# Moving the last third of a group normalisation ahead of a projection tile in a two-layer hybrid trunk

## The edit

On TensorE mean(4) and mean(5) now stand behind tile 0, with blocks 6 and 7 of tile 1 between them and var(4) and var(5), and blocks 4 and 5 of tile 1 behind those; tile 2 is projected in one piece. On ScalarE the squares of units 4 and 5 stand ahead of the first tile's sum of squares. On VectorE centre(4), centre(5) and then leave(0) stand ahead of finish(2) and finish(3). The variance, root and finish of units 4 and 5 stay behind leave(1).

```diff
@@ TensorE
                     project(0, [4, 5])
-                    project(1, [6, 7, 4, 5])
                     mean(4)
                     mean(5)
-                    project(2, [0, 1, 2, 3, 6, 7])
+                    project(1, [6, 7])
                     var(4)
                     var(5)
-                    project(2, [4, 5])
-                    for t in ORD[3:]:
+                    project(1, [4, 5])
+                    for t in ORD[2:]:
@@ ScalarE
                     for u in (2, 3):
                         root(u)
+                    for u in (4, 5):
+                        square(u)
                     for i, t in enumerate(ORD):
...
                         if i == 1:
-                            for u in (4, 5):
-                                square(u)
                             for u in (4, 5):
                                 root(u)
@@ VectorE
                     variance(2)
                     variance(3)
+                    centre(4)
+                    centre(5)
+                    leave(0)
                     finish(2)
                     finish(3)
-                    leave(0)
                     for i in range(1, 9):
...
                         if i == 1:
-                            centre(4)
-                            centre(5)
                             variance(4)
                             variance(5)
                             finish(4)
```

## The program it belongs to

```python
mu = jnp.mean(o, axis=-1, keepdims=True)
var = jnp.mean(jnp.square(o - mu), axis=-1, keepdims=True)
on = ((o - mu) * lax.rsqrt(var + GN_EPS)).reshape(B, L, RWKV_W)
on = on * lp['rw_lnx_g'].astype(F32) + lp['rw_lnx_b'].astype(F32)
...
mixed = jnp.concatenate([jax.nn.silu(mla_gate) * o_mla,
                         jax.nn.silu(rw_gate) * o_rw,
                         jax.nn.silu(gm_gate) * o_gm], axis=-1)
out = jnp.einsum('ble,ed->bld', mixed, lp['w_out'])
y = x + gate[:, None] * rms_norm(out, lp['norm_post_g'])
```

## Where the time went without the edit

| | us |
|---|---|
| median of 3 runs | 1953.6 |
| lowest to highest | 1951.41 to 1963.07 |
| the profiled execution's own time | 1953.6 |
| its span | 1951.6 |
| TensorE matmul, busy | 1838.5 (94%) |
| VectorE, busy | 896.2 (46%) |
| ScalarE, busy | 511.0 (26%) |
| GpSimd, busy | 181.6 (9%) |

### One profiled run, no edit

One profiled execution on the slowest core, in us unless ns is written; L12 is line 12 of the kernel. 1 busy time (PEld: TensorE's weight loads), 2 busy tenths in 40 slices (PEclk: granted clock), 3 DMA queues, 4 the chain that ended last, 5 costly groups with the idle time before them and its releaser, 6 DMA issues. The chain is left out here.

```text
span 1951.6 us, 45852 instructions
## 1 busy us (share of the span) xinstructions
PE 1838.5 (94%) x19344; PEld 1142.8 (59%) x19344; DVE 896.2 (46%) x1985; ACT 511.0 (26%) x1186; POOL 181.6 (9%) x175
## 2 busy tenths in 40 slices
PE   3999999999999899989969999999999989999998
PEld 2565666666665566654436656766666656666443
DVE  2115124233485777755230340332326767777542
ACT  3111122222331343422221111222224123433221
POOL 0010000002331200000000200000013330000000
PEclk9999999999999999999989999999999999999999
DMA  9600000000023666643255001010002057665441
GB/s 381 240 12 28 22 22 22 22 22 22 23 68 113 188 201 190 184 151 151 79 204 204 1 28 32 12 33 22 22 11 63 28 157 209 188 187 155 167 163 43
DMA packets 105543, 198.66 MB, mean 102 GB/s; under 512 B 17410, under 2 KB 87580, under 8 KB 101620
## 3 DMA queue, kind: packets, MB, share of 16 engines
q1 hardware_dynamic: 105332, 195.67, 30.5%
HBM read 182.81 MB, written 21.26 MB: 105 GB/s over the span
## 5 line engine op out<-in xcount | busy, mean ns | idle before, releaser
L825 PE MATMUL PB<-RB,R 128*128 128x344 f32 x1632 | 493.2, 455 | 0.0
L825 PEld LDWEIGHTS PB<-RB,R 128*128 128x128 f32 x1632 | 302.0, 190 | 156.4 <-issue 15.2
L1691 PE MATMUL PB<-WUQ,Q 32*32 32x256 f32 x5120 | 201.9, 386 | 19.1 <-DVE WUQ L1872 10.4
L2075 PE MATMUL PB<-RB,R 128*128 128x512 f32 x488 | 211.4, 593 | 0.0
L1872 DVE STREAM_TRANSPOSE WUQ<-RB 128x512 f32<-128x512 f32 x316 | 203.5, 680 | 17.1 <-DMA RB<-in_cache 12.9
L2075 PEld LDWEIGHTS PB<-RB,R 128*128 128x128 f32 x488 | 92.4, 190 | 114.0 <-issue 111.9
L985 ACT ACTIVATE R<-PB 128x344 f32<-128x344 f32 x90 | 41.2, 457 | 402.0 <-PE PB L825 402.0
L1240 DVE TENSOR_TENSOR PB<-PB,CST 128x128 f32<-128x128 f32 x64 | 18.8, 294 | 222.0 <-PE PB L845 222.0
L1691 PEld LDWEIGHTS PB<-WUQ,Q 32*32 32x32 f32 x5120 | 90.7, 105 | 46.1 <-issue 31.3
L673 PE MATMUL PB<-RB,R 128*128 128x344 f32 x288 | 85.5, 460 | 1.8 <-PEq L250 1.8
L1122 DVE COPY R<-PB 128x320 f32<-128x320 f32 x16 | 7.9, 492 | 146.7 <-PE PB L684 146.7
(11 more groups left out here) (367 smaller groups left out, 2627.0 us busy)
## 6 DMA issues: line engine op xcount, KB each, us to landing
RB<-in_cache SPq DMA_DIRECT2D x512, 160.0 KB, 2.6
R<-in_w_in SPq DMA_DIRECT2D x44, 512.0 KB, 3.7
R<-in_w_ada SPq DMA_DIRECT2D x14, 1536.0 KB, 10.3
RB<-in_w_ada SPq DMA_DIRECT2D x6, 1536.0 KB, 16.6
RB<-out_x_stream SPq DMA_DIRECT2D x2, 4096.0 KB
out_x_stream<-RB SPq DMA_DIRECT2D x16, 512.0 KB
RB<-in_x_prompt SPq DMA_DIRECT2D x1, 4096.0 KB
RB<-in_w_out SPq DMA_DIRECT2D x8, 512.0 KB, 3.9
```

Of the source, the lines that this page charges most:

```text
L825: mm = pe.matmul(jobbank(j)[:, 0:CH], ring[:, blkno[n] % 4, k, :], hT[:, k, chunk(c)], start=(k == 0), stop=(k == KT - 1))
L1691: mm = pe.matmul(PB[qp[o], 2 * (h % 2) + q % 2, 0:256], Q4[qp[q], g, :], k[qp[q], c], start=(g == 0), stop=(g == NB - 1), skip_group_check ...
L2075: mm = pe.matmul(PB[0:n, 2 * (t % 2) + hf, :], mixT[:, k, cols(t)], wo[:, k, hf * 512:(hf + 1) * 512], start=(k == 0), stop=(k == 5))
```

## Forecast, written ahead of the run

The prediction took TensorE to bound the output projection, with no work added and every wait met with time to spare. Its terms summed to 0 us per layer, giving 1953.6 us, range 1949 to 1959.

## Measured

Slower: a run takes 0.87% more time than it did.

| | before | after |
|---|---|---|
| median of 8 runs, us | 1955.9 | 1972.05 |
| lowest to highest, us | 1951.41 to 1963.07 | 1970.79 to 1985.81 |
| the profiled execution's span, us | 1951.6 | 1973.2 |
| TensorE matmul, busy us | 1838.5 | 1845.8 |
| VectorE, busy us | 896.2 | 894.8 |

The changed kernel is slower: the ratio of its time to the time before is 1.0087, 95% interval 1.0068 to 1.0106. That is 13 to 21 us of 1955.9. The table's medians give 1.0083; the median of all 25 executions of the changed kernel is 1973.04 us, which gives 1.0088.

The account below looks back on a forecast made before the run.

Parts of the forecast that it names:

- TensorE bounds this stage, and the change adds no work to it: Output projection, once per layer: matmuls follow each other without idle time, no instruction is added or removed; 0 us unless new waits.
- VectorE must first wait for mean(4) and mean(5), so leave(0) ends at 891.1 us and finish(3) at 900.3: VectorE in the output projection: idle until mean(4), mean(5) at 885.2 us, then centring and leave(0); finish(3) 15 us later.
- TensorE needs finish(3) before tile 2's blocks 4 and 5, at 903.5, which leaves 3.2 us spare: TensorE at tile 2's blocks 4 and 5: finish(3), ending at 900.3 us, is needed at 903.5; 3.2 us spare.
- Tile 2's start needs only the first half of leave(0), at 889.9: TensorE at tile 2's start: leave(0)'s first half is needed by 893.2 us and there at 889.9; 3 to 4 us spare.
- Tiles 3 and 4 have 3 to 4 us spare: TensorE at the starts of tiles 3 (906.9 against 902.9 us) and 4 (920.6 against 917): 3 to 4 us spare.
- The variance step gains 7 us that nobody waits for: Variance step of the output projection stage: it gains 7 us, but nobody waits for it.
- The strongest way to end slower: VectorE's serial chain runs 5 us longer, so TensorE waits 2 us for finish(3) in each of two layers: 1957.6 us.
- The sum: Output projection, all effects together: 0 us per layer.

## Looking back

### Why the prediction was wrong

The prediction was no change, 1953.6 us with a range of 1949 to 1959; the kernel became 0.87% slower. **The main cause: at tile 2 TensorE waits 6.72 us in each layer for finish(3), VectorE's last step on unit 3 of the group norm (the second 128 features of the middle third of the tokens), because tile 2's two project calls were merged into one while the same change made finish(3) 14 us later.** With the two calls put back in the changed kernel, and nothing else, the ratio to the time before was 0.9994 and the wait was gone. With finish(2) and finish(3) put back ahead in the changed kernel, tile 2 still in one call, the ratio was 0.9996; with only tile 2's calls merged in the kernel before, it was 0.9989. Neither part costs anything alone.

The wait stands at the head of the helper:

```python
def project(t, ks):
    ...
    if 4 in ks:
        pe.wait_ge(gn_done, 2 * ((min((t + 1) * P, T) - 1) // CH) + 2)
    for k in ks:
        ...
```

For tile 2 the count is 4, the finishes of units 0 to 3.

- *TensorE bounds this stage, and the change adds no work to it.* Right. TensorE ran without a gap before, and every kernel without the wait at tile 2 had the same 81.5 us in the stage (from the run of projections at 870.26 us to the start of tiles 6 and 7), whatever order mean and var had.
- *VectorE must first wait for mean(4) and mean(5), so leave(0) ends at 891.1 us and finish(3) at 900.3.* (leave(0) is VectorE's two operations on tile 0 after its sum of squares; the first frees its PSUM banks.) Right: 890.8 and 899.8. The lateness was foreseen.
- *TensorE needs finish(3) before tile 2's blocks 4 and 5, at 903.5, which leaves 3.2 us spare.* **This is the step that failed.** It took the need from the data, where only blocks 4 and 5 read the finished units. The program asks for it elsewhere: in project, `if 4 in ks` stands ahead of the loop over the blocks, so a call that holds block 4 waits before block 0. As one call, tile 2 wanted finish(3) when tile 1 was done, at 893.1, where it was 6.7 us late. Two calls ask six blocks later, which is 6 x 1.72 = 10.3 us. The diff's line `for t in ORD[2:]` says this, and it was read as the same work in one piece. With the two calls put back the forecast slack was there: tile 2's blocks 4 and 5 began at about 903.3, and finish(3) had ended at 899.7, 3.6 us before.
- *Tile 2's start needs only the first half of leave(0), at 889.9.* Wrong for the same reason. That half did end at 889.4, and the start had a second condition.
- *Tiles 3 and 4 have 3 to 4 us spare.* Borne out with the two calls back: one run of 136 instructions without a wait, while VectorE was as late as in the changed kernel. Tiles 3 and 4 began there at about 906.8 and 920.5, and their banks had come free at 902.3 and 916.2.
- *The variance step gains 7 us that nobody waits for.* It gained nothing. VectorE was busy with finish(2), finish(3) and leave(1) until 903.6, and variance(4) began at 903.59, against 903.09 before. No time hung on it, but the earlier mean and var of units 4 and 5 brought their finish no sooner.
- *The strongest way to end slower was VectorE's chain being 5 us longer than added up, for 1957.6 us.* It was not: the chain came 0.5 us shorter. This rival named the right wait, and put it at the wrong place.
- *What an idle stretch costs behind it* was no term of the sum. Within the 6.72 us without a matmul the granted clock fell to 0.50 (1.2 GHz), and it stayed there for some microseconds behind them: 2.1 us more in the first layer and 3.0 in the second. With seven matmuls put into the wait it stayed at 1.00, and those 5.1 us came back. The Trainium skill, in TensorE: Matmul & The Clock Gate, under "What's actually happening", says that the array's clock is gated by how busy it has recently been; the trace agrees, with 0.65 in the 6.04 us behind the wait and 1.00 before it.
- *The sum.* 13.4 us of waits, 5.1 of clock and 0.5 left over make 19.0 us more on 163 in the two stages; the whole time rose by 13 to 21 us. The 2.6 us by which the two profiled spans differ beyond that are not explained by the change. Of them 1.7 arise in a run of 144 matmul instructions between the two stages, which took 43.57 us at a granted clock of 0.96 instead of 41.88 at 1.00; the same 43.57 us stand in the traces of two of the kernels tried whose time was that of the kernel before. The four kernels tried, which all run the same program up to this block, reached it between 860.6 and 867.0 us, so differences of that size outside the stage carry no meaning.

### What to carry to other kernels

When a reordering merges or splits calls of a helper, look where in the helper the waits stand. A wait at the head of a call belongs to its first instruction, and merging two calls moves it forward by all the work of the first. A slack must be worked out from the place where the program waits, and not from where the data is read. On an engine that runs without gaps, price an idle stretch with what the clock does behind it: here 6.7 us of waiting cost 9 to 10.

### What the runs showed of the hardware

The length of the low clock was not the same for the same idle stretch: after 6.72 us of idle time in both layers TensorE lost 2.1 us in the first and 3.0 in the second. In the first the granted clock reads 0.79 from 896.50 to 898.00 and 0.50 from there to the end of the wait at 899.96; it reads 0.50 up to 904.00 and 1.00 from 905.00. In the second it reads 0.50 from 1870.50, with the wait ending at 1874.33, and 1.00 only from 1881.00: it fell earlier in the idle stretch and came back later behind it. An idle stretch of 0.71 us, in the kernel with the filled wait, cost no clock at all: the granted clock read 1.00 in it and behind it.

With no gap in the stage, a float32 product of 128x128 by 128x512 took 0.86 us from start to start at the full clock, as two instructions of 0.43 us in the profile.
